# Eight-core hybrid encoder layer: new hold times in the PSUM bank table, and a fixed lead for the 1 MB weight loads

**Profiler page.** How to read it: one execution, slowest core, us unless ns; L and a number is a source line. 1 busy time by engine, 2 the same in 40 slices (tenths; PEclk the granted TensorE clock), 3 DMA queues, 4 the chain that set the end, 5 groups by cost and what they waited for, 6 DMA issues and landing times.

```text
span 2764.1 us, 46882 instructions; the slowest of 8 cores (2722.7 to 2764.1 us)
## 1 busy us (share of the span) xinstructions
PE 2446.7 (89%) x11520; PEld 1129.9 (41%) x11520; DVE 1916.6 (69%) x3346; ACT 1722.0 (62%) x2329; POOL 1752.6 (63%) x1938
## 2 busy tenths in 40 slices
PE   1557676999999989999999999999999999999997
PEld 0223232444444444444444444444444444444443
DVE  1365554777868777786877778686777778686763
ACT  0286463675848576684857667584857658485751
POOL 2467455666666766666676766667676666666553
PEclk9779898999999999999999999999999999999998
DMA  9985987777685776767687686768677777867563
GB/s 186 176 211 140 207 179 179 254 215 216 207 236 182 215 229 215 217 213 230 189 218 236 192 243 211 212 198 239 199 207 237 220 215 212 228 183 221 186 183 132
DMA packets 399656, 571.23 MB, mean 207 GB/s; under 512 B 225312, under 2 KB 241696, under 8 KB 381984
## 3 DMA queue, kind: packets, MB, share of 16 engines
q1 hardware_dynamic: 391184, 546.73, 67.5%
q0 software_dynamic: 8208, 21.50, 5.3%
HBM read 434.42 MB, written 104.86 MB: 195 GB/s over the span
## 4 chain that ended last, share of the span: by engine, by line
PE 49%; DMA 16%; SPq 9%; POOL 8%; issue 8%; DVE 6%; ACT 3%; POOLq 0%; DVEq 0%; ACTq 0%
PE pb L482 6%; PE pb L568 6%; PE pb L533 6%; PE pb L554 6%; PE pb L561 6%; DMA rs<-wss 6%; PE pb L527 5%; PE pb L548 5%; SPq L1031 4%; DMA qkT<-qkr 4%; DMA wss<-rs 3%; PE pb L577 2%; SPq L431 2%; POOL rA L897 2%; POOL qkr L895 2%
## 5 line engine op out<-in xcount | busy, mean ns | idle before, releaser
L832 DVE TENSOR_TENSOR_SCAN ti<-av,carry,ta 128x512 f32<-128x512 f32 x128 | 256.7, 2005 | 213.1 <-POOL ta L948 213.0
L920 POOL TENSOR_TENSOR rB<-rA,ob 128x512 bf16<-128x512 f32 x128 | 163.7, 1279 | 297.4 <-DVE rA L801 253.0
L812 DVE SCALAR_TENSOR_TENSOR xc<-pb,dq,xc 128x511 f32<-128x511 f32 (+2 forms) x384 | 286.6, 746 | 39.6 <-ACT xc L633 9.7
L466 PE MATMUL pb<-rt,hT 128*128 128x512 bf16 x1024 | 230.7, 387 | 71.5 <-DMA hT<-hb 71.5
L482 PE MATMUL pb<-rt,hT 128*128 128x512 bf16 x1024 | 255.0, 394 | 41.3 <-DVE ob L837 41.3
L548 PE MATMUL pb<-hT,rs 128*128 128x512 bf16 x1024 | 262.0, 402 | 25.3 <-DMA rs<-wss 25.3
L561 PE MATMUL pb<-retT,rs 128*128 128x512 bf16 x1024 | 245.0, 383 | 20.2 <-DMA rs<-ws 12.1
L577 PE MATMUL pb<-rt,mrg 128*128 128x512 bf16 x1024 | 238.3, 387 | 23.7 <-DMA rt<-wt 11.7
L606 ACT CAST qkr<-rA 128x512 bf16<-128x512 f32 x64 | 39.5, 618 | 347.7 <-POOL rA L897 312.3
L554 PE MATMUL pb<-hT,rs 128*128 128x512 bf16 x1024 | 244.5, 382 | 5.9 <-ACT ta L645 5.9
L568 PE MATMUL pb<-lruT,rs 128*128 128x512 bf16 x1024 | 243.6, 381 | 5.9 <-DMA rs<-ws 4.5
(11 more groups left out here) (101 smaller groups left out, 5441.6 us busy)
## 6 DMA issues: line engine op xcount, KB each, us to landing
rs<-wss SPq DMA_DIRECT2D x720, 256.0 KB, 3.6
rt<-wts SPq DMA_DIRECT2D x120, 1024.0 KB, 7.5
xb<-x SPq DMA_DIRECT2D x64, 512.0 KB, 4.6
hscr<-xb SPq DMA_DIRECT2D x64, 512.0 KB, 3.5
ob<-hscr SPq DMA_DIRECT2D x64, 512.0 KB, 4.6
out<-ob SPq DMA_DIRECT2D x64, 512.0 KB, 10.6
rscr<-rB SPq DMA_DIRECT2D x128, 128.0 KB, 2.4
rs<-ws POOLq DMA_DIRECT2D x48, 256.0 KB, 5.8
```

Of the source, the lines that this page charges most:

```text
L466: i = e.matmul(to, hT[m % 3][:, kc, s * 128:(s + 1) * 128], w[:, kc * 512:(kc + 1) * 512], start=(kc == 0), stop=(kc == 7))
L812: e.scalar_tensor_tensor(xc[p][:, n:512], x[:, 0:512 - n], Q(w, c), xc[p][:, n:512], ALU.mult, ALU.add).then_inc(d_cv, 1)
L832: e.tensor_tensor_scan(ti[p][:], av[p][:], ta[p][:], carry[:, c:c + 1], ALU.mult, ALU.add).then_inc(d_sn, 1)
```

**Timings so far.**

| what | value |
|---|---|
| time, median of 3 runs | 2775.94 us (2770.98 to 2972.7) |
| time of the profiled execution | 2765.63 us |
| its span, slowest core (core 5) | 2764.1 us |
| spans of the 8 cores | 2722.7 to 2764.1 us |
| busy, TensorE matmul | 2446.7 us (89%) |
| busy, VectorE | 1916.6 us (69%) |
| busy, ScalarE | 1722.0 us (62%) |
| busy, GpSimd | 1752.6 us (63%) |
| mean granted TensorE clock | 0.960 on core 5, 0.960 to 0.970 over the cores |
| moved by DMA | 571.23 MB, mean 207 GB/s |

**Reference program.**

```python
BATCH, SEQ, D_MODEL, CHUNK = 8, 8192, 1024, 64
h = layer_norm(x, ln_in_g, ln_in_b)
proj = h @ w_in[layer]                      # 1024 x 7168
q, k, v, g_ret, x_lru, g_lru, m_ret, m_lru = jnp.split(proj, offsets, axis=-1)
ret = chunk_retention(rotary(q), rotary(k), v)        # 4 heads, state carried over chunks
ret = head_group_norm(ret, ret_gn_g[layer], ret_gn_b[layer])
ret_branch = (jax.nn.silu(g_ret) * ret) @ w_ret_proj[layer]
xc = causal_depthwise_conv(x_lru, conv_w[layer], conv_b[layer])
hl = rg_lru(xc, w_rg_a[layer], b_rg_a[layer], w_rg_x[layer], b_rg_x[layer], lru_lambda[layer])
lru_branch = (jax.nn.silu(g_lru) * hl) @ w_lru_proj[layer]
merged = (jax.nn.sigmoid(m_ret + b_merge[layer, 0]) * ret_branch
          + jax.nn.sigmoid(m_lru + b_merge[layer, 1]) * lru_branch)
h = layer_norm(DEEPNORM_ALPHA * h + merged @ w_out[layer], ln_out_g[layer], ln_out_b[layer])
```

**Modification.** The hold times from which the bank table is made are replaced by longer ones, and a load of a 1 MB unit from the scratch is planned no earlier than 35 us ahead of the unit's first planned use. The casting loads, the 256 KB loads and the order of the items on TensorE stay as they are.

```diff
 ITEM_US = 1.75
+T_AHEAD_US = 35.0
...
         for j, u in enumerate(units):
             if j >= SLOTS[r]:
                 at = last[units[j - SLOTS[r]]][0] + ITEM_US + 0.05
+                if r == "t" and u[:2] in seen:
+                    at = max(at, first[u][0] - T_AHEAD_US)
             elif j:
                 at = -50.0 + j + 4 * (r == "s")
...
-HOLD_US = {"qk": 3.6, "v": 2.8, "y": 3.4, "xl": 6.0, "sc": 1.2, "kv": 2.2, "a": 1.6, "i": 2.4, "mr": 3.0, "g": 3.8, "o": 5.0,
-           "ml": 3.2, "gl": 3.4, "pr": 3.4, "pl": 3.4}
+HOLD_US = {"qk": 5.0, "v": 8.0, "y": 4.5, "xl": 7.6, "sc": 4.0, "kv": 3.5, "a": 2.6, "i": 2.6, "mr": 5.8, "g": 8.3, "o": 5.4,
+           "ml": 6.7, "gl": 5.4, "pr": 6.3, "pl": 5.9}
```

**Effect.** New time over old: 0.9706, so faster.

| what | before | after |
|---|---|---|
| time, median | 2775.81 us (5 runs) | 2698.56 us (5 runs) |
| ratio to before | | 0.9706, 95% interval 0.9687 to 0.9725 |
| span of the profiled run, slowest core | 2764.1 us | 2697.0 us |
| mean granted clock over the cores | 0.960 to 0.970 | 0.972 to 0.979 |
| TensorE matmul busy, slowest core | 2446.7 us (89%) | 2420.5 us (90%) |

The kernel is 2.9% faster, some 77 us, close to the forecast time.

The account below looks back on a forecast made before the run. The prediction took TensorE to bound the kernel once started, idle for little more than three waits. It summed 2776 - 50 (bank table) - 36 (loads) = 2690 us, 8 times in 10 between 2642 and 2738.

Parts of the forecast that it names:

- The forecast of 2690 us and a faster kernel: Whole kernel: 2690 us predicted, with chance 0.74 for faster by over 2%, 0.22 for within 2%.
- about 50 us back from the bank table: TensorE waits of `g` and gate `i` for banks: longer holds give both followers other banks, returning 50 of 64.5 us.
- 36 us back from the loads: Second block's `mr`: moving and spreading next q, k, first v loads returns 36 of 56 us of wait and slow clock.
- the first 600 us gain nothing: Start of the kernel: it waits for casts and input tiles, so the change gains nothing there.
- The slow clock: Behind the `mr` wait eight matmuls take 3.57, then 2.78 us, against 1.89: 2.6 us per tile, about 31 over 12.
- the moved loads would take something back: Later blocks: moved loads meet the 256 KB loads there, so 36 us of 56 is counted back.
- The counter-case of 2860 us: Moved q, k, v loads each delay a weight unit 2 to 3 us, costing some 225 us; 0.04 for over 2% slower.

**Why the time fell, and which steps of the prediction held.**

**The main cause.** The kernel before sent three 1 MB weight loads out within 4 us at the end of the first half of each macro tile, where four 512 KB output stores go out as well. Everything issued beside or behind them landed late: the output store in 11.7 us in place of 3.6, a 256 KB weight unit in 11.1 us in that stretch. So the SiLU of the first `g` and the weights of the second `mr` were late, once per tile, and TensorE stood and then ran on at the slow clock, most of all on the slowest core. Planning 1 MB loads at most 35 us ahead of use took them out of that place. With that lead alone the kernel has a ratio of 0.9711 to before, against 0.9706 for the whole change. Bunching as such is not the cause: with the same three loads still together, but 25 to 28 us later, behind the stores, the ratio was 0.9715. That run moved the loads away both from the stores and from the first refills of the ring of 6; which of the two meetings counts for more wasn't tried.

**The forecast of 2690 us and a faster kernel** held: 2698.56 us. That the number was met is luck: it was a sum of two terms, 50 us from the bank table and 36 us from the loads, of which the first came to nothing and the second to all of the gain.

**The step that failed: about 50 us back from the bank table.** It was said that the holds were too short and that with the new ones both followers of a late reader would get other banks. With the new holds alone the kernel took 2776.92 us, ratio 0.999. For `g` the table never changed: it stands behind `pr` on its bank in six blocks of eight either way. Its wait went from 35.1 to 46.4 us on the slowest core with the whole change, and from 53.1 to 45.5 in the mean over the cores; with the new holds alone it was 40.2 us on the slowest core. For the gate `i` the bank did change and its 29.4 us went, but the wait of `mr` for weights rose from 25.3 to 59.5 us. Two waits in a row had one late burst behind them, and freeing the first only let TensorE reach the second sooner. The 29.4 us were also a figure of the slowest core: on the other seven the gate `i` waited 11.7 us or less. The SiLU was late because a store was late, and the trace of before had shown that: ScalarE waited for the store of `ob`, 78.9 us in sum.

**The other term, 36 us back from the loads, was far too small.** The mechanism was right: three 1 MB loads together, a late unit for `mr`, the slow clock behind the wait. The loads were read wrongly in part: the three that meet are the second g unit and the next q and k, the first v unit goes out later, and the plan moves q, k and that v unit by 81, 86 and 46 us, not 65, 70 and 30. And the term leaves out two things that also belong to the loads: the wait of gate `i`, which with the lead alone goes although the table is the old one, and the start-up. The lead was worth all of the 77 us.

**That the first 600 us gain nothing** failed too. The fifth macro tile starts 26.3 us earlier in the mean over the cores (755.7 to 729.4 us, one execution each), 23.2 of them with the lead of the q, k and v units alone, none with that of the g units. The reloads of q, k and v for the second and third tile were moved later, by 13 to 86 planned us, in a start in which the DMA engines are busy to 0.93 over the first 200 us, with casts and copies to the scratch among others. By what route that reaches TensorE is open: from 100 to 600 us its wait for the conv cast of GpSimd fell from 46.5 to 33.8 us on the slowest core and that for the transposed retention output from 8.1 to 0.7, while waits for casting loads rose.

**The slow clock** was read rightly, with a size that depends on the place. In the tile that was read, eight matmuls took 3.57 and the next eight 2.78 us behind the wait, in place of 1.89, which makes 2.6 us. That tile is a high one: over the steady tiles the first eight took 3.48 us in the mean on the slowest core and 2.2 to 2.8 us on the others, and TensorE was busy 1.5 us longer per tile than after the change, in the mean over the cores. The granted clock was 0.98 to 0.99 in the steady tiles; after, it is 1.00. A wait of 3.2 us per tile put into the kernel after, with no transfer moved, brought 3.54 us for the eight matmuls behind it and cost 1.6 us of clock per tile. The Trainium skill, TensorE: Matmul & The Clock Gate, What's actually happening, says that the throttled state is the default and that activity lifts it; the trace agrees, with 3.54 us behind an idle stretch.

**That the moved loads would take something back** held, by a small amount: `y` waits 20.6 us for the copy of `v` and 4.5 us for its weights. With the three loads kept together at the later place the first of these is 1.2 us, so that it belongs to the loads at the end of the tile or to what follows from them; which of these isn't shown. The counter-case of 2860 us, in which each moved load delays a 256 KB unit by 2 to 3 us, didn't come (nor does its sum come out: 225 us taken back from a forecast of 2690 make about 2915): those units land in 4.0 us in the median in place of 3.6, and TensorE waits 5.0 us in sum for them between 600 and 2700 us on the slowest core.

**What to carry to other kernels.**

When two waits follow each other in every round, look for one late thing behind both before adding their times up: freeing the first (29.4 us) only fed the second (25.3 to 59.5 us, each on the slowest core). A wait read on the slowest core alone can be that core's own, so read it on another core too before it is counted. A prefetch that starts as soon as its slot is free can start too early: it takes the DMA engines from stores and small loads that are due sooner, so give large loads a place in the round where nothing urgent is in flight, rather than the earliest one. And before a resource table is tuned, check that the new numbers really change the pairing that waits.

**What the runs showed of the hardware.**

For the same 5.6 MB in 18 us at 310 GB/s, a 256 KB load took 11.1 us at one place and 5.4 at the other, by what was in flight beside it; the store of `ob` took 3.6, 6.0, 8.8 and 11.7 us with none, one, two and three 1 MB loads around it, on the slowest core of each run. The Trainium skill, DMA: Bandwidth & Descriptors, Queues, rings and completion order, says that within each DMA engine the descriptors of a queue are taken in the order of the ring. The trace fits this, in that small transfers of the one SyncE queue landed late where 1 MB loads and 512 KB stores had gone out with them, 11.1 us against a median of 3.6; but if all transfers in flight shared the engines evenly it could look the same, and no run here tells the two apart.

The granted clock around the wait for weights, in windows of the kernel before (busy us and matmuls of TensorE, weight loads, VectorE, ScalarE, GpSimd, then granted clock, DMA share, GB/s):

```profile
1453.00:1459.00 6.00, 2.72 (x13) 1.08 (x11) 2.89 (x6) 3.41 (x7) 3.90 (x5) 0.89 1.02 406
1459.00:1465.00 6.00, 5.88 (x17) 2.31 (x18) 2.75 (x5) 4.58 (x6) 1.20 (x3) 0.54 1.03 408
```

TensorE had stood 0.96 and then 2.43 us with a few short matmuls between; in the 6 us behind, the granted clock was 0.54, nearly all of it at the lower of its two levels, 1.2 GHz. In the mean over the cores, waits of this kind so cost about one and a half times their length: 3.2 us of waiting and 1.6 us of clock per tile with the wait put in, and in the kernel before 2.6 us of waiting (1.97 for `mr` and 0.60 for the gate `i`) and 1.5 us of clock. Not every such wait brought the slow clock: of 61 waits of 1.5 to 4 us ahead of the second `mr` in the steady tiles of the kernel before, on all cores, 47 were followed by eight matmuls that took longer than 1.89 us.
